# Two coupled blocks on one core: GELU as one table activation, index scores woven into projection jobs, sums and gate products on parts of the array

## The chip, the cores and the metric

The kernel runs on one core of a Trainium2 chip. The metric is the device time of one execution in microseconds (us). The engines are TensorE (PE, matmuls; its weight loads are shown as PEld), VectorE (DVE), ScalarE (ACT), GpSimd (POOL) and SyncE (SP, which issues DMA).

## The reference, cut to what matters

Two transformer blocks work on 512 tokens of width 1024, all in float32. The change touches the first block between its input projection and the first pair of attention heads:

```python
u = rms_norm(x, norm1_w) @ w_in       # split into rnn_x, rnn_gate, q, k, v, iq, ik, iw, g
xc = causal_depthwise_conv(rnn_x, conv_w, conv_b)
r = sigmoid(block_diag_linear(xc, wa, ba)); i = sigmoid(block_diag_linear(xc, wx, bx))  # 16 blocks of 64 x 64
log_a = -8 * r * softplus(-lam); h_t = a_t * h_{t-1} + sqrt(1 - a_t^2) * (i_t * xc_t)
y_rnn = h * gelu(rnn_gate)            # gelu in its tanh form
q = rms_norm(q per head of 64, q_norm_w); k = rms_norm(k per head, k_norm_w); ik = rms_norm(ik, ...)
score = sum over 8 index heads of relu(iq_h . ik) * iw_h / sqrt(512)   # per query and key
idx = the 128 best visible keys of each query; attention of q with these k, v only
```

## The kernel before

Activations lie transposed: a tile is 128 features by 512 tokens. The weights of all projections come as 264 **jobs** of 1024 x 128, numbered in the order of PE. SP loads a job into one of four slots of w_raw, ACT rounds it to fp32r (`split(k)`: w_hi, line 915), POOL forms the rest (w_lo, line 300), and PE makes 8 groups of 3 matmuls (w_hi with a_hi, w_hi with a_lo, w_lo with a_hi, lines 329 to 331) into one of two PSUM banks. `open_job(k)` waits until the job two places before was taken out of its bank (semaphore job_taken); `take(k, dst)` does that on DVE and multiplies by rstd. `split(k)` waits for the end of job k-4.

Every engine runs its own hand-written order; semaphores tie them. The order of PE around the change:

- jobs J_IK, J_IQ (4), J_K (2); then the **index scores** (line 408): 24 matmuls in float32, one for each of 3 token tiles (256, 384, 512 columns) and 8 heads. A tile of iq holds two heads; ikz holds the index key once in its upper and once in its lower half, with zeros in the rest, so that a full 128-row matmul picks one head. ACT applies Relu (line 988), DVE accumulates with the weights iw (lines 1446, 1439).
- jobs J_Q (8) and J_RNN. ACT squares each q tile (line 1002), and behind each job PE makes its **sums of squares per head** (line 426: four matmuls with the squares as weights, 2 columns out). `spread` (line 370) turns 1/rms of the keys into a tile of PSUM. On DVE each take of q is followed by two of the 16 **selection rounds** (lines 1542, 1545: max and match_replace on three score tiles), which mark the best keys.
- the **recurrence**, four turns of two feature tiles: per turn four jobs (J_RNN+4i+2 to +5, alternately a tile of rnn_x and a tile of rnn_gate), and `rnn_gates(f)` (line 437) twice: two matmuls of 128 x 128 x 512, whose weights are block-diagonal with two blocks of 64. DVE: take, take, `conv_tail` (three products), the inner GELU products, take, `rnn_input` for both tiles, take, `conv_tail` of the next tile, `rnn_scan` and `rnn_low` for both. ACT: `conv_head`, splits, `rnn_decay` (Tanh, Tanh, Exp, Exp, Tanh, lines 1034 to 1039), `rnn_root` (line 1043, Sqrt), `rnn_high`. GELU is Square on ACT (1022), a product on DVE, Tanh on ACT (1026), and a product on DVE.
- at i = 3 the first score products of attention (line 444), then J_G0, and pairs of heads: `scores`, `turn` (transposes, line 471), P times V (line 506, the output strips of 64 side by side).

`keep` (the mask from the selection) and `rq` (the reciprocal root of q's sums) are made on DVE between take(J_RNN+1) and the first turn. The second block has in line 636 products on 64 x 64 quarters of the array.

Of the kernel before, what the change touches and what calls it, by code (L numbers as in the profile page):

```python
# [28 lines left out]
ALU = mybir.AluOpType  # L29
# [88 lines left out]
def build(nc, w_all, x_t, mem_t, vecs, consts, rg_w, consts2, row_table, out):  # L118
    with ExitStack() as ctx:
# [15 lines left out]
        cst = sb("cst", [P, 4 * P + 8])  # L135
# [29 lines left out]
        ikz = tiles(30, 2)  # L165
        rel = tiles(32, 2)
        q_raw = tiles(9, 8)
        y_att = tiles(Y_ATT, 8)
# [12 lines left out]
        rg = [arena[:, 0, :], arena[:, 1, :]]  # L181
# [3 lines left out]
        ra = [arena[:, 17, :], arena[:, 18, :]]  # L185
        rt = [arena[:, 8, :], arena[:, 19, :]]
# [122 lines left out]
        kqn = small[:, 132:133]  # L309
        g_dec = small[:, 0:16].rearrange("p (a n) -> p a n", n=8)  # L310
# [5 lines left out]
        neg_sinks = small[:, 64:72]  # L316

        @block.tensor
        def _(pe):
# [81 lines left out]

            pe.wait_ge(s("ik_landed"), 16)
            pe.wait_ge(s("job_taken"), 5)
            for n in range(24):
                t, h = 1 + n // 8, n % 8
                if n >= 3:
                    pe.wait_ge(s("idx_relu"), n - 2)
                mm(s_ps[n % 3][:, 0:P * (t + 1)], p1[:, J_IQ + h // 2, t * P:t * P + P],
                   ikz[:, h % 2, 0:P * (t + 1)], start=True, stop=True).then_inc(s("idx_mm"), 1)
            job(J_Q, a_hi, a_lo)  # L410
# [3 lines left out]
            pe.wait_ge(s("ik_normed"), 1)  # L414
            pe.wait_ge(s("iw_ready"), 1)
            for k in range(8):
                job(J_Q + k + 1, a_hi, a_lo)

                if k == 0:
                    pe.wait_ge(s("qk_inv"), 2)  # L420
                    for c in range(2):
                        spread(t_ps[c], 4 + 2 * c, rows=slice(0, 64))
                        spread(t_ps[c], 5 + 2 * c, rows=slice(64, 128)).then_inc(s("qk_spread"), 1)
                pe.wait_ge(s("qk_sq"), k + 4)
                for t in range(QT):
                    ins = mm(sums[:, t, 2 * k:2 * k + 2], sq[:, (k + 1) % 2, t * P:t * P + P], halves,
                             start=True, stop=True)
                ins.then_inc(s("qk_sum"), 1)
            job(J_RNN + 1, a_hi, a_lo)
            pe.wait_ge(s("qk_root"), 3)  # L430

            def rnn_gates(f):

                u = f % 2
                pe.wait_ge(s("conv_done"), f + 1)
                for c in range(2):
                    ins = mm(rnn_ps[u][c][:], rgw[:, f, c * P:c * P + P], rc[u], start=True, stop=True)
# [1737 lines left out]
```

## Time and profile before

| | us |
|---|---|
| median of 3 runs (lowest, highest) | 1619.91 (1619.91, 1620.09) |
| profiled execution, whole | 1619.36 |
| its span, first to last instruction | 1617.3 |
| PE busy | 1593.6 (99%) |
| POOL / DVE / ACT busy | 794.6 / 721.0 / 670.3 |
| DMA | 149.78 MB, mean 93 GB/s |

The profile is of one execution. Its views are the page (totals), the timeline of an engine (start and duration of each instruction, in order; equal neighbours merged into one line with a count), and the stretches (busy time of every engine, the granted clock of TensorE). A float32 matmul appears as two records. Matmuls are pipelined: their durations overlap, so that the spacing of their starts tells what they cost.

### The profile page before, as it was taken

How to read it: one execution, taken by the hardware profiler on the slowest of the kernel's cores; microseconds unless marked ns; L12 is line 12 of the kernel's file. 1: busy time of each engine (PE TensorE's matmuls, PEld its weight loads, DVE VectorE, ACT ScalarE, POOL GpSimd, SP SyncE). 2: the span in 40 equal slices, each digit the busy share in tenths (PEclk: the TensorE clock that was granted, in tenths of full speed). 3: DMA queues.
4: the chain of work that ended last, by engine and by line, in shares of the span. 5: the costliest groups of instructions: out<-in, count | busy, mean ns of one | idle time of the engine just before them, and what ended most of it. 6: DMA issues, size and time to landing. Idle time of an engine off the chain costs nothing. (4 is left out here: it accounts for less than half of the span.)

```text
span 1617.3 us, 22551 instructions
## 1 busy us (share of the span) xinstructions
PE 1593.6 (99%) x7646; PEld 1292.0 (80%) x7646; DVE 721.0 (45%) x1370; ACT 670.3 (41%) x1079; POOL 794.6 (49%) x1060
## 2 busy tenths in 40 slices
PE   7999999999999999999999999999999999999997
PEld 6787777777888888888888878778978888888886
DVE  5497996664233212121132444653223651452354
ACT  5424685554334323232233434643543442333332
POOL 5244573333555455545554542256635465565553
PEclk9999999999999999999999999999999999999998
DMA  5222222113332232323233321133323223223231
GB/s 182 92 79 78 79 91 79 53 57 103 102 101 95 91 104 91 104 91 104 91 101 103 108 77 53 53 104 113 122 70 100 91 91 104 91 94 106 86 104 65
DMA packets 45077, 149.78 MB, mean 93 GB/s; under 512 B 4616, under 2 KB 7824, under 8 KB 45008
## 3 DMA queue, kind: packets, MB, share of 16 engines
q1 hardware_dynamic: 38592, 139.48, 26.7%
q10 hardware_dynamic: 6416, 9.36, 1.7%
q8 instruction: 46, 0.75, 0.2%
q14 instruction: 23, 0.19, 0.0%
HBM read 146.58 MB, written 2.11 MB: 92 GB/s over the span
## 5 line engine op out<-in xcount | busy, mean ns | idle before, releaser
L300 POOL TENSOR_TENSOR w_lo<-w_raw,w_hi 128x256 fp32r<-128x256 f32 x1056 | 794.4, 784 | 798.5 <-ACT w_hi L915 797.8
L329 PE MATMUL job<-a_hi,w_hi 128*128 128x512 f32 (+1 forms) x1056 | 406.5, 385 | 10.1 <-POOL w_lo L300 10.1
L331 PE MATMUL job<-a_hi,w_lo 128*128 128x512 f32 (+1 forms) x1056 | 398.4, 377 | 0.0
L330 PE MATMUL job<-a_lo,w_hi 128*128 128x512 f32 (+1 forms) x1056 | 398.2, 377 | 0.0
L915 ACT ACTIVATE w_hi<-w_raw 128x1024 fp32r<-128x1024 f32 x264 | 274.9, 1050 | 276.6 <-PE job L331 269.3
L329 PE MATMUL job<-b_hi,w_hi 128*128 128x512 f32 x952 | 375.4, 394 | 0.4 <-DVE b_lo L1439 0.4
L331 PE MATMUL job<-b_hi,w_lo 128*128 128x512 f32 x952 | 370.9, 390 | 0.0
L330 PE MATMUL job<-b_lo,w_hi 128*128 128x512 f32 x952 | 370.5, 389 | 0.0
L329 PEld LDWEIGHTS job<-a_hi,w_hi 128*128 128x128 f32 x1056 | 199.2, 189 | 52.5 <-DVE a_lo L1439 10.8
L330 PEld LDWEIGHTS job<-a_lo,w_hi 128*128 128x128 f32 x1056 | 199.4, 189 | 37.2 <-issue 1.9
L331 PEld LDWEIGHTS job<-a_hi,w_lo 128*128 128x128 f32 x1056 | 199.1, 189 | 37.1
L329 PEld LDWEIGHTS job<-b_hi,w_hi 128*128 128x128 f32 x952 | 178.8, 188 | 38.1 <-issue 1.5
L331 PEld LDWEIGHTS job<-b_hi,w_lo 128*128 128x128 f32 x952 | 178.7, 188 | 37.6
L330 PEld LDWEIGHTS job<-b_lo,w_hi 128*128 128x128 f32 x952 | 178.9, 188 | 36.1 <-issue 0.5
L1442 DVE TENSOR_TENSOR arena<-arena,job 128x512 f32<-128x512 f32 (+1 forms) x88 | 60.4, 686 | 255.9 <-PE job L331 249.9
L1442 DVE TENSOR_TENSOR arena<-job,rstd 128x512 f32<-128x512 f32 x116 | 79.4, 687 | 155.6 <-PE job L331 129.7
L1439 DVE SCALAR_TENSOR_TENSOR arena<-arena,vec 128x512 f32<-128x512 f32 x112 | 103.7, 926 | 60.4 <-ACT arena L1390 53.0
L930 ACT ACTIVATE sq<-arena 128x512 f32<-128x512 f32 x48 | 30.1, 630 | 114.9 <-DVE arena L1442 111.7
L1390 ACT ACTIVATE arena<-arena,vec 128x512 f32<-128x512 f32 x44 | 35.6, 808 | 87.8 <-DVE arena L1442 87.8
L1442 DVE TENSOR_TENSOR a_lo<-arena,a_hi 128x512 f32 (+1 forms) x58 | 40.1, 692 | 62.5 <-ACT a_hi L1135 42.2
L1134 ACT ACTIVATE arena<-arena 128x512 f32<-128x512 f32 x32 | 20.2, 632 | 106.5 <-DVE arena L1439 106.5
L1439 DVE SCALAR_TENSOR_TENSOR arena<-job,rstd 128x512 f32<-128x512 f32 x32 | 22.1, 692 | 91.2 <-PE job L331 86.6
(271 smaller groups left out, 1359.8 us busy)
## 6 DMA issues: line engine op xcount, KB each, us to landing
w_raw<-w_all SPq DMA_DIRECT2D x264, 512.0 KB, 3.5
arena<-x_t ACTq DMA_DIRECT2D x8, 512.0 KB, 5.9
arena<-rg_w ACTq DMA_DIRECT2D x1, 1024.0 KB, 6.5
arena<-row_table ACTq DMA_DIRECT2D x2, 512.0 KB, 4.3
arena<-mem_t ACTq DMA_DIRECT2D x1, 1024.0 KB, 6.5
out_t<-arena SPq DMA_DIRECT2D x4, 256.0 KB, 2.4
out_t<-arena ACTq DMA_DIRECT2D x4, 256.0 KB, 2.5
arena<-consts ACTq DMA_DIRECT2D x1, 384.0 KB, 4.0
```

The costliest lines, as they stand in the source:

```text
L300: nc.gpsimd.tensor_tensor(w_lo[:, sl, c], raw[:, sl, c], w_hi[:, sl, c].bitcast(F32), ALU.subtract).then_inc(s("lo_ready"), 1)
L329: mm(ps[:, 0:n], w_hi[:, sl, c], hi[:, kt, 0:n], start=kt == 0, stop=False)
L330: mm(ps[:, 0:n], w_hi[:, sl, c], lo[:, kt, 0:n], start=False, stop=False)
L331: ins = mm(ps[:, 0:n], w_lo[:, sl, c], hi[:, kt, 0:n], start=False, stop=kt == last)
L915: fn(w_hi[:, sl], raw[:, sl], ACT.Copy).then_inc(s("hi_ready"), 1)
L930: fn(sq[:, f % 2, :], src, ACT.Square).then_inc(s("sq_ready"), 1)
L1134: fn(act_s[:, c % 2, :], act_t[:, c % 2, :], ACT.Square).then_inc(s("ff_sq"), 1)
L1390: fn(f_c[u], f_u[u][:, PAD:PAD + T], ACT.Identity, scale=vcol("conv_w2", col + 88), bias=vcol("conv_b2", col)).then_inc(s("f_head"), 1)
L1439: return v.scalar_tensor_tensor(out=out_, in0=a, scalar=sc, in1=b, op0=op0, op1=op1)
L1442: return v.tensor_tensor(out_, a, b, op)
```

## The change

Six edits, all in the first block.

1. GELU becomes one ACT activation from its own table (Gelu_apprx_tanh), made after `rnn_root`; rnn_gate gets four buffers. The Square, the Tanh and two DVE products go; the last product of `rnn_scan` becomes a plain one.
2. Index scores: each head is a 64-row matmul on its half of the array; the two heads of a tile make a pair in two banks. Pairs 0 and 1 stand ahead of J_Q, pairs 2 to 8 behind the groups of J_Q, pairs 9 to 11 behind the first groups of J_Q+1. The index key is stored twice, without zeros; four buffers for the Relu.
3. q and k tiles are copied out of PSUM by ACT, without rstd; the eps under the root is scaled to make up for that (q_eps, k_eps: three small activations early on).
4. The sums of q's squares come four tiles at a time: four matmuls, each 32 columns wide, into strips of one bank, copied by ACT, turned by four transposes, and rooted by four Sqrt.
5. Gate products: four matmuls of 64 x 64 x 512 on quarters of the array instead of two of 128 x 128 x 512. The second product lands in the other half of the partitions, so that ACT makes its Tanh in two halves.
6. On DVE, 14 selection rounds run in one piece, and one each in turns 0 and 1 of the recurrence; keep and rq move to the end of turn 2. `split(k+5)` of turns 1 to 3 moves to the end of the turn before.

```diff
-        ikz = tiles(30, 2)
-        rel = tiles(32, 2)
+        ik = arena[:, 30, :]
+        rel = tiles(32, 4)
         q_raw = tiles(9, 8)
+        q_sqr = [sq[:, 1, :], sq[:, 0, :], arena[:, 36, :], arena[:, 37, :]]
+        q_rows = [arena[:, 7, :], arena[:, 8, :]]
...
+        idx_banks = ((s_ps[0], s_ps[1]), (s_ps[2], t_ps[1]))
...
+            def idx_pair(m):
+
+                t, i = 1 + m // 4, m % 4
+                if m >= 2:
+                    pe.wait_ge(s("idx_relu"), 2 * m - 2)
+                for h in range(2):
+                    r = slice(64 * h, 64 * h + 64)
+                    mm(idx_banks[m % 2][h][:, 0:P * (t + 1)], p1[r, J_IQ + i, t * P:t * P + P],
+                       ik[r, 0:P * (t + 1)], start=True, stop=True).then_inc(s("idx_mm"), 1)
+
+            def idx_job(k, pairs):
+
+                open_job(k)
+                for kt in range(8):
+                    ins = block_of(k, [kt], a_hi, a_lo, pieces=True)
+                    if kt < len(pairs):
+                        idx_pair(pairs[kt])
+                ins.then_inc(s("job_done"), 1)
+
+            def q_sums(g):
+
+                pe.wait_ge(s("qk_sq"), 4 * g + 7)
+                for c in range(4):
+                    ins = mm(s_ps[g][32 * c:32 * c + 32, :], halves32, q_sqr[c], start=True, stop=True)
+                ins.then_inc(s("qk_sum"), 1)
+
+            def q_turn(g):
+
+                pe.wait_ge(s("q_rows"), g + 1)
+                if g == 1:
+                    pe.wait_ge(s("q_rooted"), 1)
+                for t in range(QT):
+                    ins = tp(s_ps[2][:, t * P:t * P + P], q_rows[g][:, t * P:t * P + P], ident)
+                ins.then_inc(s("q_turned"), 1)
...
-            for n in range(24):
-                t, h = 1 + n // 8, n % 8
-                if n >= 3:
-                    pe.wait_ge(s("idx_relu"), n - 2)
-                mm(s_ps[n % 3][:, 0:P * (t + 1)], p1[:, J_IQ + h // 2, t * P:t * P + P],
-                   ikz[:, h % 2, 0:P * (t + 1)], start=True, stop=True).then_inc(s("idx_mm"), 1)
-            job(J_Q, a_hi, a_lo)
+            pe.wait_ge(s("iw_ready"), 1)
+            idx_pair(0)
+            idx_pair(1)
+            idx_job(J_Q, range(2, 9))
...
             for k in range(8):
-                job(J_Q + k + 1, a_hi, a_lo)
-
                 if k == 0:
+                    idx_job(J_Q + 1, range(9, 12))
+                else:
+                    job(J_Q + k + 1, a_hi, a_lo)
+                if k < 2:
                     pe.wait_ge(s("qk_inv"), 2)
-                    for c in range(2):
-                        spread(t_ps[c], 4 + 2 * c, rows=slice(0, 64))
-                        spread(t_ps[c], 5 + 2 * c, rows=slice(64, 128)).then_inc(s("qk_spread"), 1)
-                pe.wait_ge(s("qk_sq"), k + 4)
-                for t in range(QT):
-                    ins = mm(sums[:, t, 2 * k:2 * k + 2], sq[:, (k + 1) % 2, t * P:t * P + P], halves,
+                    if k == 1:
+                        pe.wait_ge(s("k_normed"), 1)
+                    spread(t_ps[0], 4 + 2 * k, rows=slice(0, 64))
+                    spread(t_ps[0], 5 + 2 * k, rows=slice(64, 128)).then_inc(s("qk_spread"), 1)
+                if k == 3:
+                    q_sums(0)
+                if k == 5:
+                    q_turn(0)
+            q_sums(1)
+            job(J_RNN + 1, a_hi, a_lo)
+            q_turn(1)
...
+            def rnn_gates(f):
+
+                u = f % 2
+                if f == 1:
+                    pe.wait_ge(s("qk_root"), 3)
+                pe.wait_ge(s("conv_done"), f + 1)
+                for half in range(2):
+                    r, other = slice(64 * half, 64 * half + 64), slice(64 - 64 * half, P - 64 * half)
+                    mm(rnn_ps[u][0][r], rgw[r, f, 64 * half:64 * half + 64], rc[u][r], start=True, stop=True)
+                    ins = mm(rnn_ps[u][1][other], rgw[r, f, P + 64 * half:P + 64 * half + 64], rc[u][r],
                              start=True, stop=True)
-                ins.then_inc(s("qk_sum"), 1)
-            job(J_RNN + 1, a_hi, a_lo)
-            pe.wait_ge(s("qk_root"), 3)
-
-            def rnn_gates(f):
-
-                u = f % 2
-                pe.wait_ge(s("conv_done"), f + 1)
-                for c in range(2):
-                    ins = mm(rnn_ps[u][c][:], rgw[:, f, c * P:c * P + P], rc[u], start=True, stop=True)
                 ins.then_inc(s("rnn_mm"), 1)
...
+            fn(eps_sq, eps64, ACT.Copy, scale=EPS).then_inc(s("eps_step"), 1)
             norm_root(1)
             take_rstd(1)
+            act.wait_ge(s("eps_step"), 1)
+            fn(q_eps, sums[:, :, 20], ACT.Identity, scale=64.0 * EPS / D, bias=eps_sq).then_inc(s("eps_step"), 1)
             split(5)
+            act.wait_ge(s("eps_step"), 2)
+            fn(k_eps, q_eps, ACT.Copy, scale=1.0 / 64).then_inc(s("eps_step"), 1)
...
+            def act_take(k, dst):
+                act.wait_ge(s("job_done"), k + 1)
+                fn(dst, job_ps[k % 2][:], ACT.Copy).then_inc(s("job_taken"), 1)
...
+            def q_row_copy(g):
+                act.wait_ge(s("qk_sum"), g + 3)
+                fn(q_rows[g], s_ps[g][:], ACT.Copy).then_inc(s("q_rows"), 1)
+
+            def q_root(g):
+                act.wait_ge(s("q_turned"), g + 1)
+                for t in range(QT):
+                    ins = fn(rq[:, t, 8 * g:8 * g + 8].rearrange("p (c e) -> p c e", e=2),
+                             s_ps[2][:, t * P:t * P + P].rearrange("p (c e) -> p c e", e=32)[:, :, 0:2],
+                             ACT.Sqrt, bias=q_eps[:, t:t + 1])
+                ins.then_inc(s("q_rooted") if g == 0 else s("qk_root"), 1)
+
+            act.wait_ge(s("job_taken"), J_K)
+            for c in range(2):
+                act_take(J_K + c, p1[:, J_K + c, :])
+                act.wait_ge(s("job_taken"), J_K + c + 1)
+                fn(sq[:, 1 - c, :], p1[:, J_K + c, :], ACT.Square).then_inc(s("qk_sq"), 1)
+            for m in range(12):
+                idx_relu(m)
+                if m in (5, 10):
+                    split(J_Q + 3 + m // 6)
+                if m == 8:
+                    act.wait_ge(s("qk_sum"), 2)
+                    act.wait_ge(s("eps_step"), 3)
+                    for t in range(QT):
+                        ins = fn(rcol[:, t, 4:8], sums[:, t, 16:20], ACT.Sqrt, scale=1.0 / 64, bias=k_eps[:, t:t + 1])
+                    ins.then_inc(s("qk_root"), 1)
+                if m == 10:
+                    act_take(J_Q, q_raw[:, 0, :])
+            q_square(0)
+            split(J_Q + 5)
+            for c in range(1, 8):
+                act_take(J_Q + c, q_raw[:, c, :])
+                q_square(c)
+                split(J_Q + 5 + c)
+                if c == 4:
+                    q_row_copy(0)
+                if c == 6:
+                    q_root(0)
+            q_row_copy(1)
+            for k in range(J_Q + 13, J_RNN + 5):
+                split(k)
+            q_root(1)
...
-            def gelu_square(f):
+            def gelu(f):
                 act.wait_ge(s("job_taken"), J_RNN + 2 * f + 2)
-                fn(sq[:, f % 2, :], rg[f % 2], ACT.Square, scale=GELU_ROOT).then_inc(s("gelu_sq"), 1)
-
-            def gelu_tanh(f):
-                act.wait_ge(s("gelu_p"), f + 1)
-                fn(sq[:, f % 2, :], sq[:, f % 2, :], ACT.Tanh).then_inc(s("gelu_tanh"), 1)
+                fn(sq[:, f % 2, :], rg[f % 4], ACT.Gelu_apprx_tanh).then_inc(s("gelu_ready"), 1)
...
-                fn(ri[u], rnn_ps[u][1][:], ACT.Tanh, scale=0.5, bias=scol(40, f)).then_inc(s("rnn_tanh"), 1)
+                even, odd = slice(0, 64), slice(64, 128)
+                fn(ri[u][even], rnn_ps[u][1][odd], ACT.Tanh, scale=0.5, bias=scol(40, f)[even]).then_inc(s("act_step"), 1)
+                fn(ri[u][odd], rnn_ps[u][1][even], ACT.Tanh, scale=0.5, bias=scol(40, f)[odd]).then_inc(s("rnn_tanh"), 1)
...
             for i in range(4):
                 k, f = J_RNN + 4 * i, 2 * i
-                gelu_square(f)
-                split(k + 5)
+                if i == 0:
+                    split(k + 5)
                 conv_head(f + 1)
                 split(k + 6)
-                gelu_square(f + 1)
                 rnn_decay(f)
-                gelu_tanh(f)
                 split(k + 7)
                 rnn_decay(f + 1)
-                gelu_tanh(f + 1)
                 split(k + 8)
                 if i < 3:
                     conv_head(f + 2)
                 rnn_root(f)
                 rnn_root(f + 1)
+                gelu(f)
+                gelu(f + 1)
+                if i < 3:
+                    split(k + 9)
                 rnn_high(f)
                 rnn_high(f + 1)
...
-            for c in range(8):
-                for _ in range(TOP_K // 8 // 8):
...
-                if c < 7:
-                    take(J_Q + c + 1, q_raw[:, c + 1, :])
...
+            for n in range(TOP_K // 8 - 2):
+                top_round()
+                if n in (1, 3):
+                    key_norm(n // 2)
...
-            def gelu_inner(f):
-                u = f % 2
-                dve.wait_ge(s("gelu_sq"), f + 1)
-                stt(sq[:, u, :], sq[:, u, :], GELU_A, rg[u], ALU.add, ALU.mult).then_inc(s("gelu_p"), 1)
-
             def rnn_input(f):
 
                 u = f % 2
                 dve.wait_ge(s("conv_done"), f + 1)
                 did(stt(ri[u], ri[u], 1.0, rc[u], ALU.add, ALU.mult))
                 stt(rt[u], rt[u], 1.0, rr[u], ALU.add, ALU.mult).then_inc(s("rnn_m"), 1)
-                dve.wait_ge(s("gelu_tanh"), f + 1)
-                did(stt(sq[:, u, :], sq[:, u, :], 1.0, rg[u], ALU.add, ALU.mult))
 
             def rnn_scan(f):
 
                 settle()
                 did(v.tensor_tensor_scan(rr[u], ra[u], ri[u], 0.0, ALU.mult, ALU.add))
                 settle()
-                stt(rt[u], sq[:, u, :], 0.5, rr[u]).then_inc(s("rnn_y"), 1)
+                dve.wait_ge(s("gelu_ready"), f + 1)
+                tt(rt[u], sq[:, u, :], rr[u], ALU.mult).then_inc(s("rnn_y"), 1)
...
+                take(k + 3, rg[(f + 1) % 4])
                 conv_tail(f + 1)
-                gelu_inner(f)
-                gelu_inner(f + 1)
+                if i < 2:
+                    top_round()
...
+                if i == 2:
+                    settle()
+                    did(v.memset(keep[:, 0, 0:64], 0.0))
...
+                        did(ts(keep[:, t, 0:w], score[:, t - 1, 0:w], (UNSEEN + TAKEN) / 2, MASKED, ALU.is_gt, ALU.mult))
+
+                    dve.wait_ge(s("qk_root"), 3)
+                    did(v.reciprocal(rq[:], rq[:]))
+                    settle()
+                    did(ts(rq[:], rq[:], -1.0))
```

## Rows read from the trace of the kernel before

**Rows 1.** The page, busy time and share of each engine.
```profile
PE 1593.6 (99%) x7646; PEld 1292.0 (80%) x7646; DVE 721.0 (45%) x1370; ACT 670.3 (41%) x1079; POOL 794.6 (49%) x1060
```
**Rows 2.** Timeline of PE (start us, duration us, engine, line), around the index scores.
```profile
54.90 0.39 PE L331 MATMUL job<-a_hi,w_lo 128*128 128x512 f32 x1
55.13 3.29 PE L408 MATMUL score<-arena 128*128 128x256 f32 x14
...
72.29 0.40 PE L329 MATMUL job<-a_hi,w_hi 128*128 128x512 f32 x1
```
**Rows 3.** Timeline of PE, first matmul of two q jobs in a row.
```profile
94.24 0.47 PE L329 MATMUL job<-a_hi,w_hi 128*128 128x512 f32 x1
...
100.62 0.47 PE L329 MATMUL job<-a_hi,w_hi 128*128 128x512 f32 x1
```
**Rows 4.** Timeline of PE, first matmuls of jobs 16, 17, 21 and 25.
```profile
138.12 0.39 PE L329 MATMUL job<-a_hi,w_hi 128*128 128x512 f32 x1
...
143.56 0.39 PE L329 MATMUL job<-a_hi,w_hi 128*128 128x512 f32 x1
...
163.42 0.39 PE L329 MATMUL job<-a_hi,w_hi 128*128 128x512 f32 x1
...
188.71 0.39 PE L329 MATMUL job<-a_hi,w_hi 128*128 128x512 f32 x1
```
**Rows 5.** Timeline of PE, a pair of 64-row score matmuls inside a job.
```profile
268.08 0.40 PE L331 MATMUL job<-a_hi,w_lo 128*128 128x512 f32 x1
268.41 0.48 PE L444 MATMUL score<-arena 64*128 64x256 f32 x1
...
269.84 0.40 PE L329 MATMUL job<-a_hi,w_hi 128*128 128x512 f32 x1
```
**Rows 6.** Timeline of PE, quarter matmuls between two jobs of the second block.
```profile
958.64 0.39 PE L329 MATMUL job<-b_hi,w_hi 128*128 128x512 f32 x1
...
959.41 0.67 PE L636 MATMUL turn<-arena 64*64 64x128 f32 x16
...
960.81 0.40 PE L329 MATMUL job<-b_hi,w_hi 128*128 128x512 f32 x1
```
**Rows 7.** Timeline of PE, four transposes, and one P times V product.
```profile
247.28 0.60 PE L454 MATMUL turn<-cst,arena 128*128 128x128 f32 x4
...
262.59 2.37 PE L506 MATMUL o<-arena 128*64 128x512 f32 x16
```
**Rows 8.** Timeline of DVE: two selection rounds begin; keep and rq; the recurrence.
```profile
79.98 1.47 DVE L1542 MAX8 small<-arena 128x8 f32<-128x256 f32 x3
...
83.19 1.48 DVE L1542 MAX8 small<-arena 128x8 f32<-128x256 f32 x3
...
142.14 0.09 DVE L1634 MEMSET arena<- 128x32 uint32 x1
...
145.37 0.68 DVE L1442 TENSOR_TENSOR arena<-job,rstd 128x512 f32<-128x512 f32 x1
...
174.22 1.28 DVE L1442 TENSOR_TENSOR arena<-job,rstd 128x512 f32<-128x512 f32 x2
...
188.33 0.68 DVE L1439 SCALAR_TENSOR_TENSOR sq<-sq,arena 128x512 f32<-128x512 f32 x1
...
199.63 1.28 DVE L1442 TENSOR_TENSOR arena<-job,rstd 128x512 f32<-128x512 f32 x2
```
**Rows 9.** Timeline of ACT: the square at 35.80, a table load, GELU's Tanh.
```profile
35.80 0.62 ACT L969 ACTIVATE sq<-arena 128x512 f32<-128x512 f32 x1
...
177.24 1.28 ACT L1034 ACT_TABLE_LOAD   x1
...
181.97 0.62 ACT L1026 ACTIVATE sq<-sq 128x512 f32<-128x512 f32 x1
```
**Rows 10.** Stretches: us; busy us of PE, PEld, DVE, ACT, POOL; granted clock, DMA share, GB/s.
```profile
1605.00:1610.00 5.00, 2.32 (x17) 1.94 (x16) 1.36 (x3) 2.17 (x3) 0.00 (x0) 0.85 0.00 0
1610.00:1617.00 7.00, 0.00 (x0) 0.00 (x0) 4.17 (x7) 0.00 (x0) 0.00 (x0) 0.50 0.80 301
```

## What the change should do to the time

> **What bounds the kernel now.** I read the page first: TensorE (PE) is busy for 1593.6 of 1617.3 us [rows 1], so only two things can move the time: work taken off PE, and waits that PE gains or loses. The second view is PE's timeline, read by the starts of its instructions, since their ends are modelled. Two jobs with nothing between them start at 138.12 and 143.56 [rows 4]: a job of 24 matmuls costs 5.44 us, 0.227 us each. Any other PE work shows as the extra time between two job matmuls. The third is the timeline of VectorE (DVE) and ScalarE (ACT) in the recurrence, to see how much slack they leave to PE. The change touches only the stretch from 55 us to 255 us, and three small ACT instructions near 35 us. Signs below: minus is faster.
>
> **A. Index scores.** Before, the phase stands between two jobs: the last job matmul starts at 54.90, the second group of the next job (its ninth part, 0.68 us in) at 72.29 [rows 2]. Extra: 72.29 - 0.68 - (54.90 + 0.227) = 16.48 us, for 24 matmuls with their waits on ACT and DVE. After, each is a 64-row half, issued in pairs on separate halves of the array. The nearest row is the attention score pair of 256 columns that already stands inside a job: last matmul before it at 268.08, second group after it at 269.84 [rows 5], so its extra is 1.76 - 0.227 - 0.68 = 0.85 us. Four passes over 256 columns at 2.4 GHz are 0.427 us; so both halves run at once, and the interruption costs another 0.42 us. Pairs of 384 and 512 columns stream 0.64 and 0.853 us, so 1.06 and 1.28 us each. Twelve pairs: the first two in a row 0.43 + 0.43 + 0.5 = 1.35; two at 0.85; four at 1.06; four at 1.28: 12.4 us. What waits: pair 2 needs the Relus of pair 0, and ACT now also takes job J_K+1 and squares it first (two instructions of about 0.6 us, the sort of [rows 9]); about 0.5 us of stall. DVE's 24 accumulations are the same, but are now fed at PE's pace: pair 11 stands behind two jobs less five groups (7.5 us), the other weaves (12.4) and the old k sums (about 1.5), so it ends at 55.1 + 0.5 + 21.4 = 77.0; a split and a take of ACT (1.6), the last Relus and two accumulations bring DVE to about 80.4. Elsewhere a pair finds the Relus of the pair before the last done. A = 12.4 + 0.5 - 16.5 = **-3.6** (from -4.1, with no stall, to 0, if each weave waits for a Relu).
>
> **B. Sums of q squares.** Jobs with the old sums start at 94.24 and 100.62 [rows 3], 6.38 apart, so eight sums cost 8 x 0.94 = 7.5 us. After there are two groups of four matmuls (512 columns, strips of 32 outputs) and two groups of four transposes. The nearest row of strips side by side is the P times V product: 2 x (512 + 384 + 256 + 128) columns, which one after another would take 4.27 us, lie within 2.37 [rows 7]; two strips of 64 run at once. I take four strips of 32 to do the same: 0.853 + 0.42 = 1.27 a group (bounds 0.85 and, one by one, 3.41 + 0.42). Four transposes lie within 0.60 us with their tail [rows 7]; I take 0.47 a group. B = 2 x 1.27 + 2 x 0.47 - 7.5 = **-4.0** (to +1.1). The spreads for the two key tiles now interrupt twice instead of once: **+0.2** (bounds 0 and 0.42).
>
> **C. Gate products.** Four jobs and two gate products start over after 188.71 - 163.42 = 25.29 us [rows 4], so one gate step of two matmuls costs (25.29 - 4 x 5.44) / 2 = 1.76 us, two streams of 0.853. After there are four on quarters of the array. The nearest row is the state product of the second block: eight quarter matmuls of 128 columns, between groups starting at 958.64 and 960.81 [rows 6]: extra 2.17 - 2 x 0.68 = 0.81 us, where one by one they would need 1.71 us of streaming and two at a time 0.85. With the 0.4 us of an interruption, that is four at a time. So 0.853 + 0.4 = 1.25 us, and C = 8 x (1.25 - 1.76) = **-4.1** (bounds: two at a time, 2.1 us, +2.8; one by one, 3.8 us, +16.4).
>
> **D. Early constants.** ACT makes three small instructions for eps; two lie between the copy of rstd and the square at 35.80 [rows 9], on which PE already waits; about 0.45 us by their size: **+0.45** (bounds 0 and 0.8).
>
> **E. Selection rounds.** A round (three max, three replaces) is 83.19 - 79.98 = 3.2 us of DVE [rows 8]. The takes of q go to ACT, so DVE runs 14 rounds without a break: with three small adds ahead and two key products between, from about 80.9 to 80.9 + 14 x 3.2 + 1.4 = 127.1, and has taken J_RNN at about 127.9. PE asks for that take when it opens job 17, behind nine more jobs (8 to 16, of which 8 ends at about 80.4): 80.4 + 8 x 5.44 + 2 x 1.5 (spreads) + 3.5 (B) = 130.4. Hidden, with some 2.5 us of slack. The other two rounds stand behind conv_tail in loop turns 0 and 1, ahead of a take that must wait for PE and of an input that must wait for ACT: hidden.
>
> **F. The recurrence.** Here lies the catch. DVE's turn repeats after 199.63 - 174.22 = 25.41 us [rows 8] beside PE's 25.29: today it is no slower only by the slack it began with. The loop runs: take(k+2), conv_head, split, table load (177.24, 1.28 us), decays of both tiles, rnn_input, take, conv_tail, two scans, two low parts, next take(k+2). GELU in one activation takes out of it a Square (0.62) and a Tanh (181.97, 0.62, of which 0.1 overlaps the next) on ACT [rows 9] and a DVE product (188.33, about 0.71 to the next) [rows 8]; the second Tanh in two halves adds about 2 x 0.6. That makes 25.41 - 0.66 = 24.75 us, against PE's new 25.29 - 1.0 = 24.3. GELU's own table load (another 1.28 us) and two activations of 0.62 fall while DVE does a convolution and a scan, with about 1.4 us to spare: nothing. So DVE loses some 0.45 a turn. How much slack it begins with: from the end of gates(1) decays (about 4.2), rnn_input (1.4), take (0.6), conv_tail (3.4), scans and products (5.2), low parts (1.4) and take(21) (0.6) are 16.8; PE needs three jobs and a gate step, 17.6. That leaves 0.8 us when PE opens job 23, 0.35 at job 27, and none when it wants to open job 31: 0.15 us late. At this very point, in turn 2, DVE now also makes keep and rq: 145.37 - 142.14 = 3.2 us [rows 8], which before stood where PE had seconds to spare. Behind them are queued take(29) and take(30); PE, having gates(6) done, waits at job 31 for take(29). F = 3.2 + 0.2 = **+3.4** (bounds 0 and 5; DVE's products are 0.7 to 1.2 us from place to place). From there to the first pair of attention both engines keep about the old distances, except that the copies of the values come later relative to PE: **+0.4**.
>
> **Sum.** -3.6 - 4.0 + 0.2 - 4.1 + 0.45 + 3.4 + 0.4 = -7.2 us. The profiled execution took 1619.36 us (span 1617.3), 0.55 below the median of 1619.91. 1619.36 - 7.2 = 1612.2; on the scale of the median **1612.7 us**.
>
> **Rivals.** (1) The stall of F doesn't come, as DVE is quicker by some 3 us: for it speaks the spread of its durations (0.7 to 1.2 us for one form); against, that the turn repeats so exactly. -3.8: 1609.0. (2) The quarters run two at a time. In the state product [rows 6] each bank is written by one half of the rows; the new gate products write each bank from both halves, into different partitions, which no row here shows. If that serializes them, a product takes 2.1 us, C turns to +2.8, and F shrinks by 1.3 as PE is later: 1618.2. The Trainium skill, TensorEngine Tiling, Restrictions and Gotchas, speaks for this one: different row tiles cannot access the same PSUM bank at once. No row of before breaks that rule, so none tests it; I hold the partitions to be what counts, since two column strips do share a bank in the P times V product [rows 7]. (3) The slower side: the quarters run one by one. The place is L437, the price 3.8 us a product, +20.5 against my C, less 3.3 as the stall of F vanishes behind it: 1630. It turns the kernel slower from 2.5 us a product on. Against it stand the 0.81 us of [rows 6]. (4) The stall of F costs PE its clock. At the end of the kernel, where PE has short work with waits between it, the granted clock of a stretch is 0.85 while PE was busy for 2.32 of 5 us, and 0.50 in the next [rows 10]: 1.2 GHz. If the gap at job 31 does the same, each us of work behind it costs two until the clock is back: between 1 us and a whole job (5.4): about 1616. The Trainium skill, TensorE: Matmul & The Clock Gate, (section Why this matters for your kernels) warns against idle gaps between bursts of matmuls. (5) The weave does nothing: ACT, which has splits and takes between the Relus, makes every pair wait, and A is near 0: 1616.5.
>
> **How the numbers follow.** Forecast 0.60 (its own range 1610 to 1615.5), (1) 0.12, (2) 0.09, (3) 0.04, (4) 0.11, (5) 0.04. 0.2% is 3.2 us, about what a measurement here can tell, so faster means below 1616.7: the forecast, (1), three quarters of (4) and half of (5) make 0.82; same 0.14; slower 0.04. The range runs from below (1), with a cheaper interruption in C, to (2): 1608 to 1618.2; it leaves out (3) and the ends of (1) and (4).
>
> **What would show it.** A: job J_Q stretched to about 14 us, with pairs of 0.85 to 1.28. B: q jobs 5.44 apart but for two breaks of about 1.3 and two of 0.5. C: quarter matmuls with 1.25 us extra; 2.1 or 3.8 decides for (2) or (3). F: one PE wait of 3 to 4 us near 215 us at the first matmul of a job, released by DVE; none means (1), and a granted clock below 1 behind it (4). I am wrong if PE waits in every turn, which would mean that the recurrence's chain is longer than counted.

## The result, and the profile after

The changed kernel takes 1617.61 us (median of 20 runs, 1616.80 to 1618.24) against 1619.94 us (20 runs, 1619.58 to 1620.47): ratio 0.9984, 95% interval 0.9978 to 0.9990. So it gained 2.3 us, where 7.2 were forecast. The time lies inside the stated range, but the gain stays below the 0.2% (3.2 us) that the forecast itself asked for to call the kernel faster; it had given faster 0.82 and no change 0.14. The profiled execution took 1617.34 us with a span of 1615.5 us, against 1619.36 and 1617.3.

The page of the changed kernel, busy time by engine; it answers to [rows 1]:

```profile
PE 1584.7 (98%) x7638; PEld 1277.2 (79%) x7638; DVE 699.7 (43%) x1343; ACT 686.3 (42%) x1108; POOL 796.8 (49%) x1060
```

PE lost 8.9 us of work, but the span lost 1.8. The new waits show in the list of what PE waited for between 130 and 264 us (engine, line, released by, us in total, times, longest). Before, it held two waits of 0.2 us in attention. After:

```profile
PE job L335 <- DVE arena L1527: 6.7, 3, 2.9
```

**The parts ahead of the recurrence.** Timeline of PE, changed kernel: one woven pair of 384 columns (it answers to [rows 2]); one group of q sums and four transposes ([rows 3]); a wait; the first matmul of job 17 ([rows 4]); a gate step on quarters ([rows 6]), its next job matmul, and the last one of that job.

```profile
60.40 0.40 PE L337 MATMUL job<-a_hi,w_lo 128*128 128x512 f32 x1
60.72 0.92 PE L415 MATMUL score<-arena 64*128 64x384 f32 x4
61.57 0.50 PE L335 MATMUL job<-a_hi,w_hi 128*128 128x512 f32 x1
...
88.85 0.90 PE L376 MATMUL turn<-cst,rcol 128*64 128x128 f32 x8 [0.91 <-DVE arena L1524]
...
101.14 0.39 PE L337 MATMUL job<-a_hi,w_lo 128*128 128x512 f32 x1
...
102.46 0.50 PE L335 MATMUL job<-a_hi,w_hi 128*128 128x512 f32 x1
...
113.25 0.39 PE L337 MATMUL job<-a_hi,w_lo 128*128 128x512 f32 x1
...
113.83 0.47 PE L335 MATMUL job<-a_hi,w_hi 128*128 128x512 f32 x1
...
137.42 0.39 PE L335 MATMUL job<-a_hi,w_hi 128*128 128x512 f32 x1
...
149.34 0.39 PE L337 MATMUL job<-a_hi,w_lo 128*128 128x512 f32 x1
149.65 0.64 PE L479 MATMUL score<-arena 64*64 64x512 f32 x1
...
150.67 0.50 PE L335 MATMUL job<-a_hi,w_hi 128*128 128x512 f32 x1
...
156.03 0.39 PE L337 MATMUL job<-a_hi,w_lo 128*128 128x512 f32 x1
```

Read by starts, with 0.227 us for the matmul ahead: the pair of 384 columns costs 61.57 - 60.40 - 0.227 = 0.94 us up to the next job matmul, whose follower comes another 0.11 us late (at 61.91), so 1.05 in all (forecast 1.06). In the same way a group of q sums costs 1.09 + 0.10 = 1.2 us (1.27) and four transposes 0.35 + 0.09 = 0.45 (0.47). The prices were right. Job 17 starts at 137.42, before at 143.56: A, B and D together gave 6.1 us, forecast 6.95. Counted from the last matmul of a job to that of the next, A gave 4.2 us (forecast 3.6: the stall of 0.5 did not come) and B 4.2 (4.0), D cost 0.5, and the two spreads cost 1.75 more than before, where 0.2 was counted. Of that, 0.91 us is PE's wait at 88.85 for the key product, which DVE does behind two rounds; the rest is the second interruption (two of 1.74 and 1.79 us without the wait, against one of 2.69 before). A gate step costs 156.03 - 149.34 - 24 x 0.227 = 1.24 us (forecast 1.25), so the eight steps of C gave their 4.1. Ten of the forecast eleven us are there in PE's own work.

**The recurrence.** Timeline of PE, changed kernel: the first matmul of jobs 23, 27 and 31, and the last one of jobs 27 and 31.

```profile
169.64 0.47 PE L335 MATMUL job<-a_hi,w_hi 128*128 128x512 f32 x1 [1.31 <-DVE arena L1527]
...
196.45 0.47 PE L335 MATMUL job<-a_hi,w_hi 128*128 128x512 f32 x1 [2.49 <-DVE arena L1527]
...
203.41 0.39 PE L337 MATMUL job<-a_hi,w_lo 128*128 128x512 f32 x1
...
225.31 0.77 PE L335 MATMUL job<-a_hi,w_hi 128*128 128x512 f32 x1 [2.92 <-DVE arena L1527]
...
232.19 0.39 PE L337 MATMUL job<-a_hi,w_lo 128*128 128x512 f32 x1
```

PE waits in every turn from the second on: 1.31 + 2.49 + 2.92 = 6.7 us. And two jobs are slow: from first to last matmul 6.96 and 6.88 us, where job 21 above takes 156.03 - 150.67 = 5.36. The stretches say why (us; busy us of PE, PEld, DVE, ACT, POOL; granted clock; DMA share; GB/s):

```profile
150.00:170.00 20.00, 18.68 (x90) 13.99 (x83) 17.18 (x19) 13.52 (x18) 12.03 (x12) 1.00 0.22 63
...
198.00:201.00 3.00, 3.00 (x9) 2.32 (x8) 1.83 (x2) 2.93 (x5) 2.82 (x3) 0.50 0.00 0
...
225.00:228.00 3.00, 2.69 (x6) 2.17 (x7) 2.64 (x5) 2.77 (x4) 0.95 (x1) 0.53 0.02 5
```

Behind the waits of 2.49 and 2.92 us the granted clock is 0.50 and 0.53, the 1.2 GHz level. That cost 6.96 - 5.36 = 1.60 and 6.88 - 5.36 = 1.52 us, 3.1 in all. The sum at the first attention scores: -6.1 - 4.1 + 6.7 + 3.1 = -0.4 us, and they start at 233.53, before at 233.90.

What PE waits for is DVE's turn. Timeline of DVE in the changed kernel, from the take at the head of one turn to that of the next:

```profile
168.81 0.68 DVE L1527 TENSOR_TENSOR arena<-job,rstd 128x512 f32<-128x512 f32 x1
...
183.30 0.68 DVE L1527 TENSOR_TENSOR arena<-job,rstd 128x512 f32<-128x512 f32 x1
183.90 3.04 DVE L1524 SCALAR_TENSOR_TENSOR arena<-arena,vec 128x512 f32<-128x512 f32 x3
186.86 1.23 DVE L1527 TENSOR_TENSOR arena<-arena 128x512 f32<-128x512 f32 x1
188.12 1.22 DVE L1669 TENSOR_TENSOR_SCAN arena<-arena 128x512 f32<-128x512 f32 x1
189.38 0.69 DVE L1527 TENSOR_TENSOR arena<-sq,arena 128x512 f32<-128x512 f32 x1
189.99 1.23 DVE L1527 TENSOR_TENSOR arena<-arena 128x512 f32<-128x512 f32 x1
191.25 1.64 DVE L1669 TENSOR_TENSOR_SCAN arena<-arena 128x512 f32<-128x512 f32 x1
192.93 1.04 DVE L1527 TENSOR_TENSOR arena<-sq,arena 128x512 f32<-128x512 f32 x1
193.89 1.81 DVE L1527 TENSOR_TENSOR b_lo<-arena,b_hi 128x512 fp32r<-128x512 f32 x2
195.62 1.27 DVE L1527 TENSOR_TENSOR arena<-job,rstd 128x512 f32<-128x512 f32 x2
```

The turn is 195.62 - 168.81 = 26.81 us, forecast 24.75. The second scan phase has the same three forms as the first, and runs slower: scan 1.64 us against 1.22, last product 1.04 against 0.69. Its first product takes 1.23 us, as that of the first phase does; alone the form takes 0.69, as experiment 1 will show. Beside it stands POOL, timeline of the changed kernel:

```profile
183.08 4.46 POOL L303 TENSOR_TENSOR w_lo<-w_raw,w_hi 128x256 fp32r<-128x256 f32 x4 [2.23 <-ACT w_hi L959]
189.68 4.87 POOL L303 TENSOR_TENSOR w_lo<-w_raw,w_hi 128x256 fp32r<-128x256 f32 x4 [2.14 <-ACT w_hi L959]
```

And in ACT's timeline the split of job k+9, which releases POOL's second group:

```profile
188.55 1.05 ACT L959 ACTIVATE w_hi<-w_raw 128x1024 fp32r<-128x1024 f32 x1
```

In the kernel before, POOL worked from 188.50 to 192.6 beside conv_tail, and was done when the scan phase began at 193.07. Timelines of POOL and DVE, kernel before:

```profile
188.50 4.09 POOL L300 TENSOR_TENSOR w_lo<-w_raw,w_hi 128x256 fp32r<-128x256 f32 x4 [1.25 <-ACT w_hi L915]
...
193.07 0.68 DVE L1442 TENSOR_TENSOR arena<-arena 128x512 f32<-128x512 f32 x1
```

The prediction reads no row of POOL's timeline.

### The profile page after: what moved, and what is told of

It reads as the page before. It is cut to its first block and busy times, and to the rows that moved or that the text cites. A ratio compares the mean times of both kernels' runs of the same rounds, so it can differ in the third digit from the quotient of the medians.

```text
span 1615.5 us, 22520 instructions
## 1 busy us (share of the span) xinstructions
PE 1584.7 (98%) x7638; PEld 1277.2 (79%) x7638; DVE 699.7 (43%) x1343; ACT 686.3 (42%) x1108; POOL 796.8 (49%) x1060
## 5 line engine op out<-in xcount | busy, mean ns | idle before, releaser
L1527 DVE TENSOR_TENSOR arena<-job,rstd 128x512 f32<-128x512 f32 x102 | 70.0, 688 | 158.0 <-PE job L337 131.0
L1524 DVE SCALAR_TENSOR_TENSOR arena<-arena,vec 128x512 f32<-128x512 f32 x112 | 99.6, 890 | 62.1 <-ACT arena L1475 53.5
```

The costliest lines, as they stand in the source:

```text
L1524: return v.scalar_tensor_tensor(out=out_, in0=a, scalar=sc, in1=b, op0=op0, op1=op1)
L1527: return v.tensor_tensor(out_, a, b, op)
```

## The experiments

Two theories stood first. **Theory 1:** the split of job k+9, moved ahead of rnn_high, puts POOL's subtractions beside DVE's scans and slows them. **Theory 2:** DVE's chain is longer for other reasons (the two half Tanhs, the third table load), and the place of the split is worth nothing. Beside them: how much do keep and rq cost, and how much the clock? Kernel 1 is the kernel of experiment 1, and so on. The kernel before was measured again beside each set: 1619.71 us for kernels 1 to 4, 1619.92 for 5 to 8, 1619.86 for 9 and 10, against 1619.94 beside the changed kernel. Between sets, differences are good to some 0.2 us.

**1. The split back at the head of the turn.**

```diff
             for i in range(4):
                 k, f = J_RNN + 4 * i, 2 * i
-                if i == 0:
-                    split(k + 5)
+                split(k + 5)
...
                 gelu(f + 1)
-                if i < 3:
-                    split(k + 9)
```

> The changed kernel with one part undone: split(k+5) of turns 1 to 3 of the recurrence stands again at the start of its turn, behind rnn_high. Theory 1 (contention): in the changed kernel this split lets POOL subtract (4.9 us) beside DVE's two scans, which take 7.0 us instead of 5.2, and the low parts 1.7 instead of 1.4; the turn of DVE is 26.8 us. Moved back, the scans return to 5.2 us, the turn to 24.9, PE's waits at jobs 23, 27 and 31 fall from 1.3, 2.5 and 2.9 to about 0, 0.6 and 2.3: 1611.5 us (1610 to 1613.5, by whether the clock still falls). Theory 2 (the new table load and GELU ahead of the last product make the turn long): nothing changes, 1617.6.

Measured: 1612.56 us (1612.00 to 1612.83), ratio 0.9954, 0.9940 to 0.9967. Timelines of this kernel in the same phase, DVE and then POOL:

```profile
184.86 1.22 DVE L1524 TENSOR_TENSOR arena<-arena 128x512 f32<-128x512 f32 x1
186.12 1.23 DVE L1666 TENSOR_TENSOR_SCAN arena<-arena 128x512 f32<-128x512 f32 x1
...
187.99 0.69 DVE L1524 TENSOR_TENSOR arena<-arena 128x512 f32<-128x512 f32 x1
188.71 1.23 DVE L1666 TENSOR_TENSOR_SCAN arena<-arena 128x512 f32<-128x512 f32 x1
...
190.57 1.47 DVE L1524 TENSOR_TENSOR b_lo<-arena,b_hi 128x512 fp32r<-128x512 f32 x2
191.97 1.28 DVE L1524 TENSOR_TENSOR arena<-job,rstd 128x512 f32<-128x512 f32 x2
```

```profile
181.08 4.46 POOL L303 TENSOR_TENSOR w_lo<-w_raw,w_hi 128x256 fp32r<-128x256 f32 x4 [2.01 <-ACT w_hi L959]
192.35 6.96 POOL L303 TENSOR_TENSOR w_lo<-w_raw,w_hi 128x256 fp32r<-128x256 f32 x8 [6.81 <-ACT w_hi L959]
```

POOL is idle from 185.5 to 192.35, and in that time DVE has its old durations again; from the first product to the next take it needs 7.11 us instead of 8.76. PE waits 0, 0.51 and 2.94 us at the three jobs, 3.3 less in all, and its clock no longer falls (3.1); the first scores come at 226.69 instead of 233.53. One moved line cost 5.05 us (4.8 when each kernel is taken against the kernel before as measured beside it), more than twice what the whole change gained. That it is POOL and not ACT's own queue shows in the changed kernel: the moved split ended at 189.60, and rnn_high, the next instruction of ACT, still waited 0.50 us for DVE. Theory 1 holds.

**2. keep and rq made in turn 2 right behind conv_tail,** where DVE waits for ACT anyway, instead of ahead of take(29).

```diff
                 if i < 2:
                     top_round()
+                if i == 2:
+                    settle()
+                    did(v.memset(keep[:, 0, 0:64], 0.0))
...
+                    did(ts(rq[:], rq[:], -1.0))
```

> The changed kernel with keep and rq moved from the end of turn 2 to behind the second conv_tail of that turn, where DVE is idle for 4.0 us. Theory 1: they cost 1.6 us of PE's wait at job 31, which falls from 2.9 to 1.4 us; with the clock behind it 1616.0 (clock still falls) or 1614.5 (it doesn't). Rival: DVE's turn is bound elsewhere and the 1.6 us are hidden: 1617.6.

Measured: 1615.03 us (1614.84 to 1615.38), ratio 0.9970, 0.9957 to 0.9982. PE waits 1.31, 2.48 and 1.31 us: the third lost 1.6. So the stall that the prediction placed at job 31 was there, at half its size (keep and rq take 224.48 - 222.92 = 1.6 us in the changed kernel, not 3.2), on top of a chain that was late by itself. The 3.2 us of [rows 8] stood beside POOL, which worked from 140.71 to 144.22; in the changed kernel POOL is idle from 221.81 on. So this term was mis-sized by the same contention, in the other direction. The first scores come at 230.30 instead of 233.53: 1.6 us of the wait, and the rest because behind the shorter wait the clock stays at 1.00.

**3. Both edits.**

> Both of the moves above in one kernel. Theory 1: DVE's turn is 24.9 us beside PE's 24.3, so PE waits for about 0, 0.5 and 1.0 us and its clock stays at 2.4 GHz: 1609.5 us. Theory 2: 1616 to 1617.6, only what the second move gives.

Measured: 1610.18 us (1609.96 to 1610.28), ratio 0.9940, 0.9926 to 0.9953: 9.5 us below the kernel before as measured beside it and 7.4 below the changed one, the best version that was run. What PE waited for between 130 and 262 us:

```profile
PE job L335 <- DVE arena L1524: 1.3, 2, 0.8
PE turn L515 <- ACT acc L1155: 0.6, 1, 0.6
```

DVE's turn is 192.44 - 167.30 = 25.14 us, still over PE's 24.3, and the rest of what is missing is lost at the start of attention: from the first scores to the first P times V product 254.29 - 225.06 = 29.2 us, after the change 261.52 - 233.53 = 28.0.

**4. PE kept busy in the gaps.** The changed kernel with three more fp32 matmuls, whose result nobody uses, behind the first gate products of turns 2 and 3.

```diff
                 rnn_gates(2 * i)
+                if i >= 2:
+                    for _ in range(3):
+                        mm(t_ps[1][:], ident, cst[:, 0:T], start=True, stop=True)
```

> The changed kernel with three float32 matmuls of 512 columns (2.56 us of PE, their result is not used) behind the gate products of tiles 4 and 6, that is in the two gaps of 2.5 and 2.9 us ahead of jobs 27 and 31. Nothing that anyone waits for is later. Theory 3 (the gap lets the clock fall to 1.2 GHz, and that costs 1.6 us in each of these two jobs): the jobs behind take 5.4 us instead of 7.0, granted clock 1.00, 1614.5 us. Rival (the long jobs 27 and 31 come from late weights or something else at this place): unchanged, 1617.6.

Measured: 1616.85 us (1616.00 to 1617.43), ratio 0.9981, 0.9972 to 0.9990: only 0.8 below the changed kernel (0.5 when each is taken against the kernel before beside it), where 3 were expected. Stretches of this kernel, around jobs 27 and 31:

```profile
196.00:199.00 3.00, 3.00 (x14) 2.41 (x14) 2.64 (x4) 2.97 (x4) 1.16 (x2) 1.00 0.33 132
...
224.00:227.00 3.00, 2.50 (x11) 2.13 (x12) 2.64 (x5) 2.58 (x4) 0.77 (x1) 1.00 0.03 11
```

The clock stays at 1.00 and both jobs take 5.4 us. That the gaps cost the clock is shown; that it cost 3.1 us of the end time is refuted. The first 1.6 of it lay beside DVE's chain, which was late anyway: the first scores come at 231.14 instead of 233.53, and 1.2 us of that is given back before the first P times V product (260.34 instead of 261.52).

**5. The quarters alone,** in the kernel before: gate products on quarters and the input gate's Tanh in two halves, nothing else.

> The kernel before, with the quarter gate products alone (and the Tanh in two halves that they bring). PE's turn falls from 25.29 to 24.3 us. Theory 1 (DVE and ACT set the length of a turn, 25.4 us before): the extra Tanh (0.6 us in each decay) makes it 26.6 us; PE waits at jobs 23, 27 and 31 for about 0.5, 2.3 and 2.3 us, its clock perhaps falls; all in all 1620.5 to 1622.5, slower than before. Rival (PE is the bound, as its busy time says, so less work on PE is time won): 8 x 0.5 us less, 1615.8.

Measured: 1623.73 us (1623.43 to 1624.24), ratio 1.0023, 1.0014 to 1.0032, slower. A part that takes 4.1 us off PE costs 3.8. DVE's turn is 202.24 - 175.28 = 26.96 us against 25.41: the two half Tanhs per step lie in its chain (0.69 + 0.68 us where one of 0.68 stood; 0.72 more each by their starts), and PE waits 4.5 us at three jobs and 0.9 + 0.6 + 0.5 at other places. One of those waits was again followed by a lower clock:

```profile
203.00:206.00 3.00, 2.93 (x9) 2.40 (x10) 2.68 (x3) 2.98 (x5) 2.86 (x4) 0.69 0.00 0
```

**6. GELU as one activation alone,** in the kernel before.

> The kernel before, with GELU as one activation alone: Square, Tanh and two products go, a third table load comes, splits stay. Theory 1: the turn of DVE is 24.2 us, below PE's 25.29, which is PE's own work: nothing is won, 1619.7 (1619.2 to 1620.2). Theory 2 (the table load and GELU ahead of the last product make the turn long): turn 26.5 us or more, PE waits in every turn, 1623.

Measured: 1618.53 us (1618.04 to 1619.72), ratio 0.9992, 0.9983 to 1.0001: no change. DVE's turn, 25.29 us, is now PE's own turn, with 6.3 us of idle time in it. It makes slack, not time; without that slack, in kernel 5, the quarters turned against themselves.

**7. The split's move alone,** in the kernel before.

```diff
                 gelu_square(f)
-                split(k + 5)
+                if i == 0:
+                    split(k + 5)
...
                 rnn_root(f + 1)
+                if i < 3:
+                    split(k + 9)
                 rnn_high(f)
```

> The kernel before, with one move alone: split(k+5) of turns 1 to 3 stands ahead of rnn_high of the turn before, as in the changed kernel. No work is added or taken away. Theory 1: POOL's subtraction now lies on the scans, which take 7.0 us instead of 5.2, so the turn of DVE is about 27.2 us and PE waits 1.2, 1.9 and 1.9 us, with the clock's fall up to 1.6 more: 1624 (1622.5 to 1627). Rival (the order of ACT's splits is of no account to DVE): 1619.7.

Measured: 1624.70 us (1623.90 to 1624.88), ratio 1.0027, 1.0017 to 1.0038: the move costs 4.8 us here, as in the changed kernel (4.8 by the same count). ACT is again not late: its rnn_high behind the moved split waited 4.41 us for DVE. Timelines of POOL and DVE, kernel 7:

```profile
190.54 9.02 POOL L300 TENSOR_TENSOR w_lo<-w_raw,w_hi 128x256 fp32r<-128x256 f32 x8 [1.81 <-ACT w_hi L915]
```

```profile
194.99 1.22 DVE L1445 TENSOR_TENSOR arena<-arena 128x512 f32<-128x512 f32 x1
196.24 1.64 DVE L1588 TENSOR_TENSOR_SCAN arena<-arena 128x512 f32<-128x512 f32 x1
```

**8. Can ACT's part of the loop be shorter?** Kernel 3 with both decays together and the splits of k+7 and k+8 behind them.

```diff
                 rnn_decay(f)
-                split(k + 7)
                 rnn_decay(f + 1)
-                split(k + 8)
+                split(k + 7)
                 if i < 3:
                     conv_head(f + 2)
+                split(k + 8)
```

> The kernel with both moves (split back, keep early), and in addition split(k+7) behind the decays of both tiles and split(k+8) behind conv_head: 0.95 us of ACT leaves the loop of the recurrence. Theory 1: the turn falls from 24.9 to 24.0 us, below PE's 24.3, so that PE's waits at jobs 27 and 31 (0.5 and 0.8 us) go: 1609.0. Rival (the turn is bound by DVE alone, ACT hides): unchanged, 1610.2.

Measured: 1613.60 us (1613.47 to 1614.74), ratio 0.9961, 0.9948 to 0.9975: 3.4 us slower than kernel 3 (3.2 when each is taken against the kernel before beside it), and my expectation missed. POOL has both jobs in one piece, from 182.31 for 9.5 us, over conv_tail and both scans:

```profile
187.36 1.64 DVE L1666 TENSOR_TENSOR_SCAN arena<-arena 128x512 f32<-128x512 f32 x1
```

The second scan, at 191.25, takes 1.65 us.

I had shown this very contention and then counted ACT alone.

**9. The old gates in kernel 3:** two matmuls over the whole array, one Tanh.

> The kernel of e3_both, but with the gate products as before: two matmuls over the whole array instead of four on quarters, and the input gate's Tanh as one activation instead of two halves. Output as the reference's. Theory 1 (a gate step on quarters is 0.51 us shorter on PE, as its starts show; of these 8 x 0.51 = 4.1 us the recurrence's chain, 25.14 us a turn against PE's 24.3, gives back only the waits): with the old gates PE needs 25.3 us a turn, the chain 24.0 (two half Tanhs less, 1.2 us), so PE waits nowhere in the loop (0.51 and 0.81 us in e3_both are gone) and the time is 1610.2 + 4.1 - 1.3 = 1613.0 us, between 1612.3 and 1613.8. Theory 2 (the quarters are worth nothing, since the loop is bound by its chain and the old form has the shorter chain): the same time as e3_both, 1610.2, within 0.5 us.

Measured: 1611.67 us (1611.53 to 1612.77), ratio 0.9950, 0.9937 to 0.9964. The view of PE's waits is empty between 130 and 260 us. The first scores start at 227.79 (kernel 3: 225.06), so 2.7 of the 2.8 expected us show in the loop; but the first P times V product starts at 255.94 against 254.29. The quarters are worth 1.5 us (1.3 when each is taken against the kernel before beside it) in the best kernel, not the 4.1 that they take off PE: 1.3 goes into waits of the loop, 1.1 into the start of attention.

**10. One split off the loop, clear of the scans:** kernel 3 with the split of k+7 behind both decays and that of k+8 behind the second rnn_high.

> The kernel of e3_both, but the split of job k+7 stands behind both decays instead of between them, and that of k+8 behind the second rnn_high instead of behind the decays. Output as the reference's. Theory 1 (what lengthened the turn in e8_decays_together was that POOL's subtractions then lay over the two scans; ACT's part of the loop did get shorter): here POOL works for one job behind the decays and is done before the scans, the other job's subtractions start after them, so the scan phase stays at 5.2 us; ACT's part shortens by 0.95 us and conv_head comes about 0.45 us later behind two splits, so the turn is about 24.6 us against 25.14, PE waits under 0.4 us at jobs 27 and 31 together, and the time is 1609.4 us, between 1608.8 and 1610.0. Theory 2 (any split moved off its place lengthens the loop, through ACT's queue and not through POOL): the turn is 25.1 us or longer and the time 1610.2 to 1613.6 us.

Measured: 1618.29 us (1616.94 to 1619.32), ratio 0.9991, 0.9982 to 1.0001. Neither theory gave this. Timelines of PE and POOL:

```profile
170.76 0.80 PE L335 MATMUL job<-a_hi,w_hi 128*128 128x512 f32 x1 [2.51 <-POOL w_lo L303]
```

```profile
167.46 9.69 POOL L303 TENSOR_TENSOR w_lo<-w_raw,w_hi 128x256 fp32r<-128x256 f32 x12 [7.43 <-ACT w_hi L959]
```

The scans kept their 0.69 and 1.23 us, as theory 1 says, but PE waited at three jobs, 7.5 us in all, for the weights themselves: it opens that job at 168, and the split behind rnn_high gave POOL its work at 167.46. The splits have a due date, which I had not worked out. Whether ACT's part can leave the loop in a third way stays open.

## Why the prediction was wrong, point by point

- **A, index scores:** right. The woven pairs cost 1.05 where 1.06 was counted, and the job is stretched to 13.9 us, as forecast. Only the stall of 0.5 us did not come.
- **B, sums of q squares:** right to 0.1 us a group. The two spreads were priced at +0.2 and cost +1.75, beyond their bound of 0.42: 0.84 for interrupting twice, and 0.91 because the second waits for a key product that DVE does behind two rounds. Under E I had placed these products between the rounds, and not asked who waits for them.
- **C, gate products:** 1.24 us a step, forecast 1.25. **Rival (2)** is refuted: the four quarters write each bank from both halves of the rows and still run together. The rule of the Trainium skill, TensorEngine Tiling (Array Packing), Restrictions and Gotchas, that different row tiles cannot use one PSUM bank at a time, would have made it 2.1 us; the 1.24 us speaks against it for halves that write different partitions. Rival (3) fell with it, and rival (5) with A.
- **D and E:** right, but for that key product; PE waits 0.33 us at 36.93 for ACT's square, and no job waits for the take behind the selection rounds.
- **F failed.** The step was "That makes 25.41 - 0.66 = 24.75 us": it took every DVE duration from before and changed only what is added to or removed from the chain. The turn was 26.81 us. Kernel 1 splits the miss of 2.06: with the split back the turn is 25.15, so 1.66 is POOL beside the scans, and 0.4 the rest, of which the half Tanhs explain 0.24 (0.72 us each, 0.6 counted). The slack of 0.8 us that was counted at job 23 so became a wait of 1.31. The second mis-sized part of F is keep and rq: 3.2 us counted, 1.6 measured. The list of moved steps that the prediction goes through has no entry for the split of k+9 and for the queue that it feeds, POOL's. The "one PE wait of 3 to 4 us near 215 us" became three with 6.7 in all, which the prediction names as the sign that the chain is longer than counted. That F could be +5 at most, "DVE's products are 0.7 to 1.2 us from place to place", was the unread hint: those 1.2 us stand where POOL works, before as after.
- **Rival (4)** came true beside F: the clock fell behind two of the three waits. Its price was taken from PE's rows, where it is 3.1 us; kernel 4, without the two falls, ends only 0.8 us earlier. The Trainium skill, TensorE: Matmul & The Clock Gate, Why this matters for your kernels, warns against idle gaps between bursts of matmuls; the trace agrees with its granted clocks of 0.50 and 0.53, though kernel 1, below, has such a gap at full clock.
- **Rival (1)**, no stall: wrong, yet kernel 3, with two edits of some lines, comes to 1610.2, 1.2 us from its 1609.0, though with 1.3 us of waits left in the loop.
- **From the first scores to P times V** +0.4 was forecast and -0.7 measured (28.0 us, before 28.7); kernels 1 to 4 need 29.2. A likely reason is that an engine that was held up in the loop finds its partners ready later on; no run tests it. It took 1.2 us of the gain of each of these kernels.

The result lies in the range by luck: the forecast's own range ended at 1615.5, and the whole one reached to 1618.2 for rival (2), whose mechanism did not occur.

## What to carry to other kernels

Before moving an instruction, follow what it releases, on every queue: a ScalarE split was the head of 5 us of GpSimd work, and that work, not the split, cost the time. When a chain paces a loop, durations on it are properties of a place, not of an instruction; read what the other engines do beside the new place. Work taken off the busiest engine pays only as far as the next chain lets it: here 4.1 us off PE cost 3.8 us without slack (kernel 5) and gained 1.5 with the slack that other edits had made (kernel 9), so change the chain first and try each part alone.

## What the runs showed of the hardware

- **DVE beside POOL.** A product of two arena tiles takes 0.69 us alone and 1.22 or 1.23 beside POOL's subtractions, a scan 1.22 and 1.64, a pair of low parts 1.47 and 1.81. DVE operations that read PSUM keep their time: the take at 183.30 takes 0.68 us with POOL at work from 183.08 on. The Trainium skill, SBUF — State Buffer, Who interferes with whom, says that a DVE instruction with two SBUF inputs contends with a GpSimd instruction that reads SBUF. The rows agree, and the 0.35 to 0.55 us that one instruction lost is less than one of POOL's four subtractions in 4.87 us. POOL pays too: the same four take 2.99 us at 177.86, where DVE is idle for most of them. Operations with one SBUF input can lose more: the three TENSOR_SCALAR of keep take 0.88 us in the changed kernel with POOL idle, and 2.02 in the kernel before, beside POOL's work.
- **The clock behind a gap is not settled by the length of the gap.** Kernel 1 waited 2.94 us at 220.06, and its granted clock stayed at 1.00:

```profile
219.00:222.00 3.00, 1.94 (x9) 1.65 (x10) 2.64 (x6) 2.05 (x3) 1.80 (x4) 1.00 0.12 18
222.00:225.00 3.00, 3.00 (x15) 2.49 (x14) 1.45 (x2) 2.93 (x4) 3.00 (x4) 1.00 0.46 162
```

  In kernel 10 a gap of 2.51 us was followed by a clock of 0.52 (stretch 171 to 174), the next, of 2.49 us, by 1.00. What else decides stays open.
- **GELU's table also holds Tanh.** In the changed kernel the gate Tanhs at 171.20 follow GELU and the copies with no table load between; each turn has three loads, at 173.31, 183.72 and 186.19, as the first one now comes with the Exp.
- **Four strips or quarters at once.** Strips of 32 outputs run four at a time (1.2 us a group, 0.853 of it streaming), quarters too (1.24), and each interruption of a job costs some 0.35 to 0.4 us beyond its streaming.
